# Values kept by pairs of heads, values and keys stored two tiles at a time, in buffers that share memory

## The chip, the cores and the metric

One Trainium2 chip, all 8 cores, one program on each. A core has TensorE (PE; its weight loads are listed as PEld), VectorE (DVE), ScalarE (ACT), GpSimd (POOL) and SyncE (SP, which here issues most DMAs), an on-chip memory of 128 partitions, and 16 DMA engines between it and the chip's main memory (HBM). The metric is the device time in microseconds of the slowest core.

## What is computed

One layer of a hybrid encoder on 2048 tokens of width 1024. After an RMS norm one input projection feeds three branches; here the first two matter:

```python
y_mla = mla_branch(cq, ckv, kpe, ...)   # 8 heads, keys of 64 + 32 (rotary), values of 64
y_fox = fox_branch(fq, fk, fv, ff, ...) # 8 heads, keys and values of 64, forget gates
y_s5 = s5_branch(s5u, ...)              # diagonal state space, 32 groups
# in each attention: softmax(q k^T * scale + mask) v, over all earlier keys
merged = sigmoid(m_mla) * o_mla + sigmoid(m_fox) * o_fox + sigmoid(m_s5) * o_s5
return x + merged @ w_out
```

All inputs and the output are float32.

## The kernel before

Every product of float32 values runs as three products of rounded parts: a value is split into a "lead" (its rounding to float32r) and a "rest" (what is left), and lead x lead, lead x rest and rest x lead are added. So each key and value exists twice, as lead and as rest.

A core owns 256 of the 2048 tokens as queries and needs keys and values of all. It computes them itself. The program has four stages, each with its own buffers:

1. `own_side` (up to about 190 us): projections of the core's own tokens, queries, gates, the state space's parameters; stored to scratch in HBM.
2. `key_side` (to about 723 us): a loop over 16 tiles of 128 tokens. PE projects a tile into four banks (l: low rank, rotary key, forget gate; k; v; u), turns normed keys, and expands the low-rank part into keys and values of the MLA branch (`up0`, `up1`). ACT writes the leads, DVE the rests, POOL the rest of x. The results go to scratch: `fv`, `mv` (values of fox and MLA), `fk`, `mn`, `mp` (keys of fox, MLA's 64 and 32 rotary rows), `u`.
3. `attend` (to about 1190 us): 16 heads, first the 8 of fox, then the 8 of MLA. For each SP loads keys, queries and values; PE finds the row maximum (`window`), scores (`score`), ACT takes the exponentials, PE weighs the values (`weigh`). The state space runs in between, a step of it per block of scores.
4. `merge`: gates, GLU, branch products, output projection.

What sets the order around the change:

- Key side, SP's loop (L786 to L806), for tile t: load xT and x_tok of tile t + 2, then wait for and issue the stores of fv(t), u(t), mv(t), fk(t), mn(t), mp(t). The last four are made while PE works on tile t + 1. All of them are on one queue, which each DMA engine works off in order.
- The buffer of each store (`fv_out`, ...) holds one tile; ACT's and DVE's next write to it waits for the store (`fv_stored`, `mv_stored`, ...). xT has two buffers, x_tok one.
- ACT's order in tile t: square of x(t + 1), which ends in rstd; copy of `l_ps` (`lora`, L959); mv lead of tile t - 1 (L975); copy of k; fk lead of t - 1; v lead (L990); leads of mn and mp of t - 1 (L938); u copy (L997); `lead_of_x` of tile t + 2 (L925), which waits for xT; copies of the expanded part (L1006). DVE's `low_rank` and PE's turn of the low-rank part (L886) need `lora`.
- Scratch of values is (head, partition, tile, 66): 64 columns and 2 of ones (zeros in the rest) whose product gives the sum of the weights. A store of one tile writes 66 floats at each place. Scratch of keys is (head, row, token); a store writes 128 floats at each place.
- Attention, SP's order (L1357 to L1375): keys(0), key_rows, values(0), keys(1), par, keys(2), values(1), w_glu, b_glu; then for every further head keys of two heads ahead and values of the next head, between them the Toeplitz blocks of the state space. Values have two buffers, one head each.
- `key_rows` are two rows (ones and the mask) that ACT copies under the MLA keys, from a buffer of its own. `w_glu` has its own memory during all of attention.

Of the kernel before, what the change touches and what calls it, by code (L numbers as in the profile page):

```python
# [22 lines left out]
P = 128  # L23
F32 = mybir.dt.float32
# [8 lines left out]
D = 1024  # L33
S = 2048
# [12 lines left out]
VH = HD + 2  # L47
GROUPS, GC, NS = 32, 16, 64
# [636 lines left out]
def key_side(nc, a, keep):  # L685
# [7 lines left out]
    with ExitStack() as ctx:  # L693
# [6 lines left out]
        junk = m.sb("junk", [P, D], BF16)  # L700
# [18 lines left out]
        fv_out = [m.sb(f"fv_{n}", [P, H, VH], F32R) for n in ("lead", "rest")]  # L719
        mv_out = [m.sb(f"mv_{n}", [P, H, VH], F32R) for n in ("lead", "rest")]  # L720
        fk_out = [m.sb(f"fk_{n}", [P, 4, P], F32R) for n in ("lead", "rest")]
        mn_out = [m.sb(f"mn_{n}", [P, 4, P], F32R) for n in ("lead", "rest")]
        mp_out = [m.sb(f"mp_{n}", [P, 2, P], F32R) for n in ("lead", "rest")]
# [7 lines left out]
        lf = w_raw[:, 0:4 * NT * H].rearrange("p (n c) -> p n c", n=4)  # L731
# [29 lines left out]
        with nc.Block() as block:  # L761
            @block.sync
            def _(sp):
# [22 lines left out]
                for t in range(NT):  # L786
                    tok = slice(t * P, (t + 1) * P)
# [7 lines left out]
                    sp.wait_ge(mv_rest, t + 1)  # L795
                    store_values(t, mv_out, ("mv_lead", "mv_rest"), mv_stored)
                    sp.wait_ge(f_split, t + 1)
                    for out, name in zip(fk_out, ("fk_lead", "fk_rest")):
                        sp.dma_start(a[name].rearrange("(j e) d t -> (e d) j t", e=2)[:, :, tok], out[:, :, :].bitcast(F32)).then_inc(f_stored, 16)
                    sp.wait_ge(n_split, t + 1)  # L800
                    for out, name in zip(mn_out, ("mn_lead", "mn_rest")):
                        sp.dma_start(a[name].rearrange("(j e) d t -> (e d) j t", e=2)[:, :, tok], out[:, :, :].bitcast(F32)).then_inc(n_stored, 16)
                    sp.wait_ge(p_split, t + 1)
# [107 lines left out]
            def _(act):  # L911
# [40 lines left out]
                for t in range(NT):  # L952
# [35 lines left out]
                    if t == 0:  # L988
                        act.wait_ge(consts, 6)
# [1205 lines left out]
```

## Time and profile before

| | |
|---|---|
| device time, median of 2 runs | 1277.29 us (1274.94 to 1279.64) |
| the profiled execution | 1276.98 us |
| its span on core 6, the slowest | 1275.3 us |
| spans of the other cores | 1231.6 to 1263.8 us |
| PE, PEld busy | 1025.7 us (80%), 834.1 us (65%) |
| DVE, ACT, POOL busy | 645.6 us (51%), 455.5 us (36%), 285.7 us (22%) |
| DMA packets | 150438, 172.98 MB, 74248 of them under 512 B |
| DMA queue of SP | share of 16 engines 69.2% |

The span is from the first to the last instruction of a core. A wait is idle time of an engine, put down to what ended it. A slice is a fortieth of the span, 31.9 us; its digits are tenths. The DMA share can be over 1, since packets of one engine overlap. All rows are of core 6 unless they say otherwise.

### The profile page before, as it was taken

Reading aid. Unit: us, or ns where it says so; the run is one execution under the profiler, and the core shown is the slowest. Engines: PE = TensorE matmul, PEld = TensorE weight load, DVE = VectorE, ACT = ScalarE, POOL = GpSimd, SP = SyncE. Lnnn points to the kernel's source line nnn. Section 1 sums busy time; section 2 is a strip of 40 time slices with the busy share of each in tenths; the row PEclk is TensorE's granted clock in tenths of the full one; section 3 lists DMA queues with packets and bytes.
Section 4 is the critical chain, followed back from the end, with each engine's and each line's share of the span. In section 5 each row is a group of like instructions: output and inputs, shape, how many; then the busy total and the mean of one; then the engine's idle time right before and its main releaser. Section 6 shows DMA issues by size and latency. Waiting matters only on the chain. (4 is left out here: it accounts for less than half of the span.)

```text
span 1275.3 us, 14152 instructions; the slowest of 8 cores (1231.6 to 1275.3 us)
## 1 busy us (share of the span) xinstructions
PE 1025.7 (80%) x5018; PEld 834.1 (65%) x5018; DVE 645.6 (51%) x1383; ACT 455.5 (36%) x803; POOL 285.7 (22%) x276
## 2 busy tenths in 40 slices
PE   3979856995589558848976069999999989889798
PEld 3857635884477446737755047777777878678677
DVE  3689537333333333324334333546364587988384
ACT  4467355322222222212233032333232354455441
POOL 2115621000000000000000133333333364553000
PEclk9989886997799778879988555565566597889799
DMA  7756756599899999989999973433244374751671
GB/s 205 245 154 212 246 174 217 123 77 96 126 148 88 89 116 138 100 103 132 140 101 95 156 213 112 89 89 89 56 105 106 80 157 128 173 153 52 235 259 50
DMA packets 150438, 172.98 MB, mean 136 GB/s; under 512 B 74248, under 2 KB 120720, under 8 KB 145440
## 3 DMA queue, kind: packets, MB, share of 16 engines
q1 hardware_dynamic: 146224, 157.22, 69.2%
q0 software_dynamic: 4144, 14.86, 4.0%
q8 instruction: 40, 0.66, 0.2%
q14 instruction: 30, 0.25, 0.1%
HBM read 116.67 MB, written 55.38 MB: 135 GB/s over the span
## 5 line engine op out<-in xcount | busy, mean ns | idle before, releaser
L1644 ACT ACTIVATE at_probs<-at_st 128x512 f32<-128x512 f32 (+1 forms) x96 | 50.5, 526 | 242.0 <-PE at_st L1514 127.9
L824 POOL TENSOR_TENSOR ke_x_rest<-key_xT,ke_x_lead 128x1024 fp32r<-128x1024 f32 x16 | 38.3, 2396 | 428.3 <-ACT ke_x_lead L925 428.3
L1740 DVE TENSOR_REDUCE at_chunk_max<-at_s 128x1 f32<-128x512 f32 x96 | 65.0, 690 | 133.8 <-PE at_s L1480 68.9
L1030 DVE TENSOR_SCALAR ke_stat<-ke_stat 128x1 f32<-128x1 f32 x16 | 2.4, 153 | 253.6 <-ACT ke_junk L930 253.6
L113 PE MATMUL ow_blk<-ow_w_rest,ow_x_lead 128*128 128x512 f32 (+1 forms) x176 | 72.6, 413 | 37.4 <-DVE ow_w_rest L508 37.4
L1510 PE MATMUL at_st<-at_q_rest,at_k_lead 64*128 64x128 f32 (+7 forms) x256 | 97.6, 381 | 1.5 <-DVEq L1754 1.5
L1512 PE MATMUL at_st<-at_q_lead,at_k_lead 69*128 69x128 f32 (+7 forms) x256 | 96.6, 377 | 0.0
L1529 PE MATMUL at_o<-at_p_lead,at_v_rest 128*66 128x256 f32 (+3 forms) x256 | 83.6, 335 | 3.0 <-DVE at_p_rest L1760 1.8
L1511 PE MATMUL at_st<-at_q_lead,at_k_rest 64*128 64x128 f32 (+7 forms) x256 | 85.6, 334 | 0.0
L1480 PE MATMUL at_s<-at_k_lead,at_q_lead 69*128 69x512 f32 (+1 forms) x96 | 50.6, 578 | 39.5 <-DMA at_q_rest<-scratch_q_rest 32.2
L1760 DVE TENSOR_TENSOR at_p_rest<-at_probs,at_p_lead 128x512 fp32r<-128x512 f32 (+1 forms) x96 | 76.1, 794 | 6.6 <-ACT at_p_lead L1645 5.1
L925 ACT ACTIVATE ke_x_lead<-key_xT 128x1024 fp32r<-128x1024 f32 x16 | 16.9, 1056 | 174.2 <-DMA key_xT<-in_xT 167.3
L508 DVE SCALAR_TENSOR_TENSOR ow_w_rest<-ow_w_raw,gain,ow_w_lead 128x512 fp32r<-128x512 f32 (+1 forms) x88 | 59.9, 744 | 36.0 <-ACT ow_w_lead L424 35.8
L1530 PE MATMUL at_o<-at_p_rest,at_v_lead 128*66 128x256 f32 (+3 forms) x256 | 73.3, 295 | 0.0
L1531 PE MATMUL at_o<-at_p_lead,at_v_lead 128*66 128x256 f32 (+3 forms) x256 | 73.2, 295 | 0.0
L1510 PEld LDWEIGHTS at_st<-at_q_rest,at_k_lead 64*128 64x128 f32 (+1 forms) x256 | 60.1, 235 | 19.8 <-issue 10.9
L1512 PEld LDWEIGHTS at_st<-at_q_lead,at_k_lead 69*128 69x128 f32 (+1 forms) x256 | 60.0, 235 | 16.8 <-issue 10.7
L114 PE MATMUL ow_blk<-ow_w_lead,ow_x_lead 128*128 128x512 f32 (+1 forms) x176 | 70.9, 403 | 0.0
L115 PE MATMUL ow_blk<-ow_w_lead,ow_x_rest 128*128 128x512 f32 (+1 forms) x176 | 70.6, 401 | 0.0
L424 ACT ACTIVATE ow_w_lead<-ow_w_raw,gain 128x512 fp32r<-128x512 f32 (+1 forms) x88 | 55.5, 694 | 41.2 <-DMA ow_w_raw<-in_w_own 28.5
L113 PEld LDWEIGHTS ow_blk<-ow_w_rest,ow_x_lead 128*128 128x128 f32 x176 | 35.8, 203 | 47.2 <-DVE ow_w_rest L508 26.6
L1511 PEld LDWEIGHTS at_st<-at_q_lead,at_k_rest 64*128 64x128 f32 (+1 forms) x256 | 64.8, 253 | 0.0
(402 smaller groups left out, 2826.6 us busy)
## 6 DMA issues: line engine op xcount, KB each, us to landing
ow_w_raw<-in_w_own SPq DMA_DIRECT2D x40, 512.0 KB, 6.4
me_w_raw<-in_w_mix SPq DMA_DIRECT2D x10, 1024.0 KB
key_xT<-in_xT SPq DMA_DIRECT2D x16, 512.0 KB, 8.2
ke_x_tok<-in_x SPq DMA_DIRECT2D x16, 512.0 KB
key_w<-in_w_key SPq DMA_DIRECT2D x24, 256.0 KB, 4.0
scratch_fv_lead<-ke_fv_lead SPq DMA_DIRECT2D x16, 264.0 KB, 13.4
scratch_fv_rest<-ke_fv_rest SPq DMA_DIRECT2D x16, 264.0 KB, 15.8
scratch_mv_lead<-ke_mv_lead SPq DMA_DIRECT2D x16, 264.0 KB, 8.4
```

The lines of the kernel that those rows point to most:

```text
L113: nc.tensor.matmul(out, v[0](k), w[1](k), start=first and k == 0, stop=False)
L114: nc.tensor.matmul(out, v[0](k), w[0](k), start=False, stop=False)
L115: ins = nc.tensor.matmul(out, v[1](k), w[0](k), start=False, stop=last and k == blocks - 1)
L508: ins = v.scalar_tensor_tensor(out=w_rest[:, n % RING, k, 0:width], in0=w_raw[:, n % RING, k, 0:width], scalar=gain[:, row:row + 1], in1=w ...
L1510: nc.tensor.matmul(out, kl[0:r, ks], qr[0:r, qs], start=True, stop=False)
L1511: nc.tensor.matmul(out, kr[0:r, ks], ql[0:r, qs], start=False, stop=False)
L1512: ins = nc.tensor.matmul(out, kl[0:f, ks], ql[0:f, qs], start=False, stop=not diagonal)
L1529: nc.tensor.matmul(out, v_rest[i % 2][:, kt, :], p_lead[:, n % RING, ps], start=kt == 0, stop=False)
L1530: nc.tensor.matmul(out, v_lead[i % 2][:, kt, :], p_rest[:, n % RING, ps], start=False, stop=False)
L1531: ins = nc.tensor.matmul(out, v_lead[i % 2][:, kt, :], p_lead[:, n % RING, ps], start=False, stop=kt == NT - 1)
L1740: v.tensor_reduce(chunk_max[r, i % 2, t, w:w + 1], s_ps[use % 2][r, :], AX.X, ALU.max).then_inc(s_out, 1)
L1760: tt(p_rest[:, n % RING, 0:cols], probs[:, n % RING, 0:cols], p_lead[:, n % RING, 0:cols].bitcast(F32), ALU.subtract).then_inc(rest_ready, 1)
```

## The change

Values are kept by pairs of heads. Scratch and buffers have (pair, partition, tile, 132): the first head of a pair has its two ones' columns in front of its 64 values, the second behind them, so that the 128 values of a pair stand together and each head still has 66 adjoining columns. The stores of fv, mv, fk, mn and mp are issued once for two tiles, in the turn of the odd one, from buffers that hold two tiles; the buffers' reuse waits for the store of the pair before. u is stored every tile. In attention SP loads the values of a pair of heads at once, twice as much every second head.

The larger buffers find room in memory that others have left: mn and mp in the raw weights' (guarded by a wait for the last split), the log gates in `junk`, key_rows in `probs` (guarded by a wait for ACT's copies; 2 rows are loaded instead of 32), one key buffer in the room of `w_glu`, which is now loaded in the last head's turn of SP, behind a wait for the last scores of head 13; `cos` and `sin` are given back after the key side.

```diff
-        fv_out = [m.sb(f"fv_{n}", [P, H, VH], F32R) for n in ("lead", "rest")]
-        fk_out = [m.sb(f"fk_{n}", [P, 4, P], F32R) for n in ("lead", "rest")]
-        mn_out = [m.sb(f"mn_{n}", [P, 4, P], F32R) for n in ("lead", "rest")]
+        fv_out = [m.sb(f"fv_{n}", [P, H // 2, 2, 2 * VH], F32R) for n in ("lead", "rest")]
+        fk_out = [m.sb(f"fk_{n}", [P, 4, 2, P], F32R) for n in ("lead", "rest")]
+        late = lambda lo, blocks: w_raw[:, lo:lo + blocks * 2 * P].bitcast(F32R).rearrange("p (j e t) -> p j e t", e=2, t=P)
+        mn_out = [late(0, 4), late(8 * P, 4)]
...
                 def store_values(t, out, names, stored):
                     for src, name in zip(out, names):
-                        sp.dma_start(a[name].rearrange("h p t d -> t p h d")[t], src[:, :, :].bitcast(F32)).then_inc(stored, 16)
+                        sp.dma_start(a[name].rearrange("j p t d -> p j t d")[:, :, t - 1:t + 1, :],
+                                     src[:, :, :, :].bitcast(F32)).then_inc(stored, 16)
+                def store_keys(t, out, names, heads, stored):
+                    tok = slice((t - 1) * P, (t + 1) * P)
+                    for src, name in zip(out, names):
+                        sp.dma_start(a[name].rearrange("(j e) d t -> (e d) j t", e=heads)[:, :, tok],
+                                     src[:, :, :, :].rearrange("p j e t -> p j (e t)").bitcast(F32)).then_inc(stored, 16)
...
                 for t in range(NT):
-                    tok = slice(t * P, (t + 1) * P)
                     if t + 2 < NT:
                         load_xT(t + 2)
                         load_tok(t + 2)
-                    sp.wait_ge(v_out, t + 1)
-                    store_values(t, fv_out, ("fv_lead", "fv_rest"), fv_stored)
+                    if t % 2:
+                        sp.wait_ge(v_out, t + 1)
+                        store_values(t, fv_out, ("fv_lead", "fv_rest"), fv_stored)
                     sp.wait_ge(u_copied, t + 1)
                     sp.dma_start(a["u"][t], u_out[:, :]).then_inc(u_stored, 16)
...
+                    if t % 2:
+                        sp.wait_ge(mv_rest, t + 1)
+                        store_values(t, mv_out, ("mv_lead", "mv_rest"), mv_stored)
+                        sp.wait_ge(f_split, t + 1)
+                        store_keys(t, fk_out, ("fk_lead", "fk_rest"), 2, f_stored)
+                        sp.wait_ge(n_split, t + 1)
+                        store_keys(t, mn_out, ("mn_lead", "mn_rest"), 2, n_stored)
+                        sp.wait_ge(p_split, t + 1)
+                        store_keys(t, mp_out, ("mp_lead", "mp_rest"), 4, p_stored)
...
                     act.wait_ge(v_done, t + 1)
-                    act.wait_ge(fv_stored, 32 * t)
+                    act.wait_ge(fv_stored, 32 * (t // 2))
...
+                    if t == 1:
+                        act.wait_ge(w_split, NP)
                     if t:
                         turned_leads(t - 1, nope)
...
-                def load_values(i):
-                    if i >= 2:
-                        sp.wait_ge(weighted, PB * (i - 1))
-                    x, h = heads[i]
+                def load_values(pair):
+                    if pair >= 2:
+                        sp.wait_ge(weighted, PB * 2 * (pair - 1))
+                    x, h = heads[2 * pair]
...
                 load_keys(0)
-                sp.dma_start(key_rows[MQ:P, :], a["key_rows"]).then_inc(rows_in, 16)
+                sp.dma_start(key_rows, a["key_rows"][0:full[0] - MQ, :]).then_inc(rows_in, 16)
                 load_values(0)
...
-                sp.dma_start(keep["w_glu"][:, :, :], a["s5_w_glu"]).then_inc(keep["glu_in"], 16)
...
-                    if b == LAG and i + 1 < NH:
-                        load_values(i + 1)
+                    if b == LAG and i % 2 == 0 and i + 2 < NH:
+                        load_values(i // 2 + 1)
+                    if n == NB_ - PB:
+                        sp.wait_ge(scored, PB * (NH - KB + 1))
+                        sp.dma_start(keep["w_glu"][:, :, :], a["s5_w_glu"]).then_inc(keep["glu_in"], 16)
...
+                    vl, vr = (v[i // 2 % 2][:, :, i % 2 * VH:(i % 2 + 1) * VH] for v in (v_lead, v_rest))
...
                 for b in range(KB):
-                    nc.scalar.activation(k_lead[b][MQ:P, :], key_rows[MQ:P, :], ACT.Copy).then_inc(mask_set, 1)
+                    nc.scalar.activation(k_lead[b][MQ:full[0], :], key_rows, ACT.Copy).then_inc(mask_set, 1)
+                act.wait_ge(mask_set, KB)
```

## Rows read from the trace of the kernel before

**Rows 1.** The table of cores, and the slices of the page (DMA).

```profile
core 2: 1263.8 us, clock 0.811
core 6: 1275.3 us, clock 0.803
DMA  7756756599899999989999973433244374751671
```

**Rows 2.** DMA of core 6 from 250 to 650 us: packets; issues with KB each.

```profile
DMA packets 88536, 46.08 MB, mean 115 GB/s; under 512 B 52918, under 2 KB 83654, under 8 KB 88516
scratch_fv_lead<-ke_fv_lead SPq DMA_DIRECT2D x12, 264.0 KB, 14.4
scratch_fk_lead<-ke_fk_lead SPq DMA_DIRECT2D x12, 256.0 KB, 10.9
```

**Rows 3.** Waits, 204 to 669 us: who, for whom, us, times, longest.

```profile
DVE ke_stat L1030 <- ACT ke_junk L930: 253.6, 14, 28.4
ACT ke_x_lead L925 <- DMA key_xT<-in_xT: 167.3, 13, 22.6
PE ke_l L886 <- DVE ke_ckv_n L1057: 59.8, 8, 13.5
ACT ke_fv_lead L990 <- DMA scratch_fv_rest<-ke_fv_rest: 10.1, 5, 3.4
```

**Rows 4.** L959; then stretches: length, PE, PEld, DVE, ACT, POOL, clock, DMA, GB/s.

```profile
L959 ACT ACTIVATE ke_lora<-ke_l,ke_rstd x16: 382/383/403, 204.2 to 668.9; 128x168 f32<-128x168 f32 x16
204.30:232.20 27.90, 21.61 (x95) 17.31 (x95) 16.85 (x42) 16.02 (x29) 2.38 (x1) 0.88 0.55 161
232.20:258.20 26.00, 26.00 (x132) 21.66 (x131) 11.11 (x37) 8.43 (x18) 2.40 (x1) 1.00 0.70 131
258.20:295.60 37.40, 29.46 (x148) 24.13 (x146) 11.05 (x37) 8.17 (x18) 2.34 (x1) 0.96 1.15 101
```

**Rows 5.** Timeline of core 7: start, duration, instruction, idle before.

```profile
586.72 0.38 ACT L959 ACTIVATE ke_lora<-ke_l,ke_rstd 128x168 f32<-128x168 f32 x1
593.12 0.36 SPq L774 DMA_DIRECT2D scratch_mv_lead<-ke_mv_lead  x1
607.27 1.06 ACT L925 ACTIVATE ke_x_lead<-key_xT 128x1024 fp32r<-128x1024 f32 x1 [5.10 <-DMA key_xT<-in_xT]
611.36 0.38 ACT L959 ACTIVATE ke_lora<-ke_l,ke_rstd 128x168 f32<-128x168 f32 x1
635.36 0.38 ACT L959 ACTIVATE ke_lora<-ke_l,ke_rstd 128x168 f32<-128x168 f32 x1
```

**Rows 6.** DMA: core 6, 424-434 us; core 7, 594-597, 597-603; core 6, 143-152.

```profile
DMA packets 1150, 0.46 MB, mean 46 GB/s; under 512 B 1059, under 2 KB 1059, under 8 KB 1150
DMA packets 2182, 0.59 MB, mean 198 GB/s; under 512 B 2076, under 2 KB 2182, under 8 KB 2182
DMA packets 2442, 1.21 MB, mean 202 GB/s; under 512 B 84, under 2 KB 2441, under 8 KB 2442
DMA packets 568, 3.37 MB, mean 374 GB/s; under 512 B 88, under 2 KB 88, under 8 KB 306
```

**Rows 7.** Timeline and DMA (732 to 752 us) of core 6 at the change of stage.

```profile
694.13 0.69 ACT L990 ACTIVATE ke_fv_lead<-ke_v,ke_rstd 128x512 fp32r<-128x512 f32 x1 [12.97 <-DMA scratch_fv_rest<-ke_fv_rest]
723.35 0.52 SPq L1343 DMA_DIRECT2D at_k_lead<-scratch_fk_lead  x1
DMA packets 1148, 4.85 MB, mean 243 GB/s; under 512 B 234, under 2 KB 414, under 8 KB 814
752.39 0.79 PE L1480 MATMUL at_s<-at_k_lead,at_q_lead 69*128 69x512 f32 x1 [7.24 <-DMA at_q_rest<-scratch_q_rest]
```

**Rows 8.** Attention, columns as in rows 4: core 6, core 1; load of w_glu.

```profile
735.50:1190.50 455.00, 427.02 (x2304) 348.48 (x2304) 274.33 (x489) 177.71 (x320) 181.11 (x131) 0.69 0.46 111
731.00:1145.00 414.00, 383.36 (x2303) 314.03 (x2303) 280.33 (x487) 177.24 (x320) 181.60 (x131) 0.78 0.51 123
w_glu<-in_s_w_glu SPq DMA_DIRECT2D x1, 1024.0 KB, 9.4
```

More of the change, by code:

```diff
@@ L838, in _ @@
                     for tile, value in zip(out, (1.0, 0.0)):
-                        src = ones[:, 0:2].unsqueeze(1).to_broadcast([P, H, 2])
-                        pool.tensor_scalar(tile[:, :, HD:], src, 0.0, value, ALU.mult, ALU.add).then_inc(consts, 1)
+                        flat = tile[:, :, :, :].rearrange("p j e n -> p (j e) n")
+                        src = ones[:, 0:EDGE].unsqueeze(1).to_broadcast([P, H, EDGE])
+                        for side in (slice(0, EDGE), slice(EDGE + 2 * HD, 2 * VH)):
+                            pool.tensor_scalar(flat[:, :, side], src, 0.0, value, ALU.mult, ALU.add).then_inc(consts, 1)
                 for t in range(1, NT):
@@ L936, in turned_leads, with value_lead @@
                     act.wait_ge(turned, t + 1)
-                    act.wait_ge(stored, 32 * t)
-                    nc.scalar.activation(out[0][:, :, :], ps[:, 0:blocks, :], ACT.Copy, scale=gain_[:, 0:1]).then_inc(lead, 1)
+                    act.wait_ge(stored, 32 * (t // 2))
+                    nc.scalar.activation(out[0][:, :, t % 2, :], ps[:, 0:blocks, :], ACT.Copy, scale=gain_[:, 0:1]).then_inc(lead, 1)
+                def value_lead(t):
+                    nc.scalar.activation(mv_out[0][:, :, t % 2, EDGE:EDGE + 2 * HD].rearrange("p j (h d) -> p j h d", h=2),
+                                         kv[:, :, NOPE:].rearrange("p (j h) d -> p j h d", h=2), ACT.Copy).then_inc(mv_lead, 1)
                 fox = (f_turned, f_ps, gain_f, fk_out, f_lead, f_stored, 4)
@@ L1098, in mla_key @@
                     dve.wait_ge(mv_lead, t + 1)
-                    tt(mv_out[1][:, :, 0:HD], kv[:, :, NOPE:], mv_out[0][:, :, 0:HD].bitcast(F32), ALU.subtract).then_inc(mv_rest, 1)
+                    lead, rest = (x[:, :, t % 2, EDGE:EDGE + 2 * HD].rearrange("p j (h d) -> p j h d", h=2) for x in mv_out)
+                    tt(rest, kv[:, :, NOPE:].rearrange("p (j h) d -> p j h d", h=2), lead.bitcast(F32), ALU.subtract).then_inc(mv_rest, 1)
                 def rest_of(t, part):
@@ L1245, in attend @@
         m = Mem(nc, ctx, "at")
-        k_lead, k_rest = ([m.sb(f"k_{n}{b}", [P, S], F32R) for b in range(KB)] for n in ("lead", "rest"))
+        GLU_BUF = (NH - KB) % KB
+        k_lead = [m.sb(f"k_lead{b}", [P, S], F32R) for b in range(KB)]
+        k_rest = [keep["k_in_glu_room"] if b == GLU_BUF else m.sb(f"k_rest{b}", [P, S], F32R) for b in range(KB)]
         q_lead, q_rest = ([m.sb(f"q_{n}{b}", [P, OWN], F32R) for b in range(KB)] for n in ("lead", "rest"))
-        v_lead, v_rest = ([m.sb(f"v_{n}{b}", [P, NT, VH], F32R) for b in range(2)] for n in ("lead", "rest"))
-        key_rows = m.sb("key_rows", [P, S])
+        v_lead, v_rest = ([m.sb(f"v_{n}{b}", [P, NT, 2 * VH], F32R) for b in range(2)] for n in ("lead", "rest"))
         probs = m.sb("probs", [P, RING, CH])
         p_lead, p_rest = (m.sb(f"p_{n}", [P, RING, CH], F32R) for n in ("lead", "rest"))
+        key_rows = probs[MQ:full[0], :, :].rearrange("p n c -> p (n c)")
         chunk_max = m.sb("chunk_max", [P, 2, OT, 2 * OT])
@@ L2109, in build @@
         with ExitStack() as front:
+            for name in ("cos", "sin"):
+                keep[name] = front.enter_context(nc.sbuf_tensor(name, [P, NT + OT, HALF], F32))
             keep["key_xT"] = front.enter_context(nc.sbuf_tensor("key_xT", [P, 2, KD, P], F32))
```

80 lines of the change are left out of this document (36 added, 44 removed).

## The prediction

> **What bounds the kernel now.** I read first the table of cores: they end within a few per cent of each other, core 6 last with 1275.3 us, core 2 close behind [rows 1]. Then the slices of the page, which cut the span into three stages: the own side up to about 190 us, the key side up to 723 us, attention and merge behind it. Through the key side the DMA digit stands at 9 [rows 1]. Full queues mean bytes or pieces, so I looked at packets next: from 250 to 650 us there are 88536 of them, 52918 under 512 B, for 46.08 MB or 115 GB/s [rows 2]. That is many small pieces. The issue list says whose: value stores of 264 KB from 128 partitions and 8 heads, 264 B a piece, and key stores of 256 KB in 128 x 4 pieces, 512 B each [rows 2].
>
> Does the DMA set the pace, or is it only busy? The waits of the stage answer: ACT waits 167.3 us, in 13 tiles, for the load of xT before it can split x; DVE waits 253.6 us for the square of x behind it; PE 59.8 us for the normed low-rank part that comes from there [rows 3]. SP's order explains it: the load of xT for tile t + 2 is issued behind all stores of tile t - 1 and drains behind them. I measure a tile from one copy of l_ps (L959) to the next: 16 of them start between 204.2 and 668.9 us, so 15 gaps take 464.7 us, 31.0 each. The second gap has PE busy for all of 26.0 us at full clock; the third takes 37.4 us, with the DMA share at 1.15 [rows 4]. Core 7 shows two undisturbed gaps in a row, 586.72, 611.36, 635.36: 24.6 and 24.0 us [rows 5]. I take 24.3 us as what a tile costs when the DMA doesn't hold it up.
>
> How a late xT becomes a long gap is seen in the same rows: mv is issued 6.4 us after the tile's start (593.12), ACT ends its wait for xT at 607.27, and 4.1 us later, behind the kv copies and the square, the next tile starts [rows 5]. So a gap is the landing of xT + 4.1 us, or 24.3 if that is more.
>
> **The change, part by part.** *Stores by two tiles.* The bytes stay the same. A value piece becomes 2 x 132 x 4 = 1056 B (a quarter as many), a key piece 1024 B (half as many). All but u goes out in the odd tile's turn of SP's loop. So in an even turn SP passes from the store of u straight to the loads for the next tile, and these find no stores ahead: I price every second gap at 24.3 us.
>
> The other gap has it all. Ahead of its xT lie mv with 1056 KB, fk 1024, mn 1024, mp 512, and xT itself has 512: 4128 KB = 4.23 MB. (The fv pair and u, 1.3 MB, go out in the middle of the tile before and have more than 10 us to drain.) At what rate? 264 B pieces went at 46 GB/s in a bad stretch and at 198 in a good one, 512 B pieces at 202 GB/s, and the stores of the own side, whose pieces are mostly of 2 KB and more, at 374 GB/s [rows 6]. 1 KB lies between the last two and nearer to the first of them: I take 250 GB/s, with 202 and 374 as bounds. Then 16.9 us for the bytes, 6.4 ahead of them, 1 for starting and landing (an estimate: core 7's 2.38 MB took 14.15 us in [rows 5], where the good rates of [rows 6] give 11.8; half of the rest), 4.1 behind: 28.4 us. A pair takes 52.7. The first gap, 27.9 us, in which weights are still split [rows 4], stays; with seven pairs 396.8 us against 464.7, so 67.9 us less. Bounds: at 374 GB/s the gap sinks to the floor of 24.3, 29 us less again; at 202 it takes 32.4, 28 us more.
>
> One row speaks against half of the change. The 512 B pieces of the keys already ran at 202 GB/s, over four times the values' bad stretch [rows 6]. The Trainium skill ("DMA: Bandwidth & Descriptors", Specifications) puts the smallest transfer for line rate at 512 B and has shorter ones read, modified and written; by it the values alone gain. With the keys' 2.62 MB still at 202 GB/s an even gap is 2.5 us longer and the sum, an estimate, some 1225 us instead of the one below.
>
> *Reuse of the buffers.* Slot 0 is written again one tile after its pair's store, as every tile is today; slot 1 never waits. Today ACT waits 10.1 us in this stretch before fv_lead for its store [rows 3]. Twice the bytes at over twice the rate are no later: 0. Should the rate not come, ACT stands there with the leads of mn and mp and the copy of u queued behind, and PE waits for all three; at most what the wait of today is again, 10 us.
>
> *The tail.* From the last tile's start (668.92) to the first load of attention (723.35) are 54.5 us [rows 4, 7], 13.0 of them an ACT wait on the old fv store [rows 7]. Without the backlog the last mv store goes out about 28 us in (20.5 to the kv copies, as on core 7, and some 7.5 of small DVE work). But it is a pair now, and with fk, mn and mp 3616 KB = 3.70 MB follow at once: 14.8 us, 1 to start, 3 for landing and barrier, 47 in all. So 7.5 us less; at the bounds of the rate 12 or 4.
>
> *Attention's start.* PE's first window waits for keys(0), which don't move. keys(1) lie behind key_rows and values(0): 256 + 2 x 528 KB before, 16 + 2 x 1056 after. 816 KB more at the 243 GB/s of that stretch is 3.4 us, and PE does wait there, 7.24 us at 752.39 [rows 7]: + 3.4. Later the values come every second head, a pair ahead, at a DMA share of 0.46 [rows 8], hidden; a pair late by its added 1.08 MB would cost 4.4 us each time.
>
> *w_glu* is loaded in the last head's turn of SP, behind the Toeplitz store and load of the last group and a wait for head 13's scores; behind it in SP stands nothing but the block's end. It took 9.4 us to land; a head lasts 28 us in the mean (455 / 16), and all keys are loaded by then [rows 8]. 0; uncovered 9.4 us, in front of the GLU product.
>
> *At nothing:* four more small fills on POOL, which does one subtraction a tile here; ACT's wait for its own mask copies, which it has issued just before; mn and mp in the weights' memory, guarded by splits that ended a tile before; the ones' columns on the other side of every second head; values read at a stride of 132, still 66 columns a matmul. Uncovered, none is more than a microsecond.
>
> Sum: 1275.3 - 67.9 - 7.5 + 3.4 = 1203.3 us, plus 1.7 between span and device time (1276.98 in this execution): **1205 us**. The median of the runs shown, 1277.29, is 0.3 above this execution.
>
> **Rivals.**
> *The stores are bound by bytes, not by pieces (slower).* Then the stage's 115 GB/s [rows 2] stays. The loaded gap becomes 6.4 + 1 + 36.8 + 4.1 = 48.3 us, and the other can't sink under 24.3 to make up for it: a pair takes 72.6 against today's 62.4, seven times, the tail is 10 us longer, the start 3.4: **1362 us**. Against it: core 7 passed 2.38 MB (mv, fk, mn, mp, xT) in the 14.15 us from 593.12 to 607.27, 168 GB/s with gaps, and big pieces ran at 374 [rows 5, 6]. It decides under 162 GB/s (33.3 MB in seven gaps and the tail, which may last 205 us); under 185 GB/s less than 2% is won.
>
> *Only the values' bad stretches go by bytes.* From 424 to 434 core 6 moved 1059 small pieces in 10 us, 46 GB/s [rows 6]. If that is a price by piece, the 1024 pieces of a pair's mv stores take 9.7 us instead of 4.3 in a bad stretch; of the first gaps shown one in two is long, so 3.5 x 5.4 = 19 us, 1224, inside my range. If by byte, 1.08 MB take 23.5: 3.5 x 19.2 = 67 us, **1272 us**, no change.
>
> *Value pieces don't join over the two tiles,* 528 B each: half way from 46 to 198 GB/s for 1.08 MB, 4.5 us in each of seven gaps: **1237 us**. Against: of the 88516 packets under 8 KB, 4862 have 2 KB or more [rows 2], some 370 a tile, which is one each for the 128 rows of xT, of x and of u; the eight runs of an xT row do join.
>
> *Attention draws another clock.* It is PE-bound: PE busy 427 of 455 us on core 6 at a granted clock of 0.69, the mean of its levels of 1.2 and 2.4 GHz, while core 1 needs 414 us at 0.78 for the same matmuls [rows 8]. Whatever sets it is not touched, but the stage starts at another moment. If the slowest core draws as core 1 does, **1164 us**; if it draws as much worse, **1246 us**. That cores 2 and 6 both lie high [rows 1] makes it unlikely that all eight are lucky.
>
> **How the numbers follow.** The forecast, 1171 to 1237 by itself, 0.72. Attention better 0.08, worse 0.05; 528 B pieces 0.04; the bad stretches by bytes 0.05; all by bytes 0.04; 0.02 for what I don't see, counted as faster. Faster by over 2%, under 1252 (2% is about what a measurement of this kernel tells from no change), is then 0.91, within 2% 0.05, slower 0.04. The range takes both bounds of the rate and the nearer part of both draws: 1165 to 1240.
>
> **What would show it.** Right: the tile starts alternate, about 24 and 28 us; ACT's 167 us for xT shrink to 60 or less and fall in every second gap; packets under 512 B nearly vanish; the key side ends near 650 us on all cores. Wrong: loaded gaps over 38 us (bytes); packets of 528 B (no joining); ACT waiting for fv stores (reuse); keys(1) more than 10 us later against the stage's start; the time from attention's first load to the end, 552 us on core 6, changed by more than 30.

## The result, and the profile after

| | before | after |
|---|---|---|
| device time, median | 1278.61 us (10 runs, 1269.43 to 1285.97) | 1142.04 us (11 runs, 1133.34 to 1180.55) |
| ratio | 1 | 0.892 (95%: 0.888 to 0.896) |
| the profiled execution | 1276.98 us | 1135.03 us |
| its slowest core | core 6, 1275.3 us | core 5, 1133.3 us |

The kernel is 10.8% faster. 1205 us was forecast, with a range that ended at 1165; the sign was right and the gain was nearly twice the one forecast. Ratios, here and below, leave out executions in a slower state, in which one die shows a lower granted clock, so they differ from the quotient of the medians by up to 0.6%. All rows of after are of core 5, the slowest.

The page: busy time, the slices, and the packets of the whole span.

```profile
PE 994.5 (88%) x5018; PEld 815.8 (72%) x5018; DVE 651.0 (57%) x1383; ACT 456.0 (40%) x803; POOL 287.7 (25%) x280
PE   2979982799999999999816999999999897897888
PEclk9989986899999999999955556756565978988899
DMA  7746594526356346265177325323633755622961
DMA packets 77177, 172.72 MB, mean 152 GB/s; under 512 B 7162, under 2 KB 49538, under 8 KB 70162
```

The bytes are those of before; the packets are half as many, and of those under 512 B a tenth is left. The 9s of the key side have moved: they stood in the line of the DMA [rows 1] and stand in PE's now. In the key loop the DMA's digits go up and down, from 2 to 6.

DMA from 250 to 518 us, nearly the whole key loop, answering to [rows 2]:

```profile
DMA packets 33943, 44.92 MB, mean 168 GB/s; under 512 B 1552, under 2 KB 29200, under 8 KB 33925
scratch_fv_lead<-ke_fv_lead SPq DMA_DIRECT2D x6, 528.0 KB, 3.4
scratch_fk_lead<-ke_fk_lead SPq DMA_DIRECT2D x6, 512.0 KB, 4.9
```

A store of twice the bytes lands in 3.4 us instead of 14.4.

Waits from 203 to 541 us, answering to [rows 3]:

```profile
DVE ke_stat L1046 <- ACT ke_junk L940: 116.9, 14, 13.0
ACT ke_x_lead L935 <- DMA key_xT<-in_xT: 29.7, 6, 5.6
ACT ke_fv_lead L1004 <- PE ke_v L116: 17.6, 8, 2.2
```

ACT still waits for xT in each of the six turns that have the stores of a pair ahead of it, 5.6 us at most, but PE waits for nothing that comes of it: the group of the low-rank part (59.8 us before) isn't in the list. ACT's wait before `fv_lead` is for PE and no longer for a store.

The tile starts (`lora`, now L973), and stretches in the columns of [rows 4]: the first four gaps, the 14 gaps behind the first (in the kernel before on core 6, then in the changed one), the stretch from the last tile to attention, and attention with the merge.

```profile
L973 ACT ACTIVATE ke_lora<-ke_l,ke_rstd x16: 383/402/403, 202.9 to 540.5; 128x168 f32<-128x168 f32 x16
202.90:230.40 27.50, 21.92 (x96) 17.50 (x95) 16.75 (x41) 16.04 (x29) 2.33 (x1) 0.88 0.51 161
230.40:252.40 22.00, 22.00 (x114) 18.41 (x114) 11.22 (x36) 8.27 (x18) 2.35 (x2) 1.00 0.26 88
252.40:279.20 26.80, 26.80 (x135) 22.28 (x134) 11.23 (x36) 8.28 (x18) 2.26 (x2) 1.00 0.64 208
279.20:296.50 17.30, 17.30 (x94) 14.59 (x93) 11.05 (x36) 8.07 (x18) 2.51 (x2) 1.00 0.33 108
232.20:668.90 436.70, 336.98 (x1583) 273.67 (x1582) 154.79 (x503) 112.63 (x234) 30.88 (x13) 0.87 1.07 113
230.40:540.50 310.10, 309.40 (x1584) 258.23 (x1584) 156.01 (x503) 113.05 (x236) 31.16 (x14) 1.00 0.50 163
540.00:581.00 41.00, 22.39 (x109) 17.96 (x107) 22.86 (x80) 13.04 (x23) 0.37 (x3) 0.80 0.38 130
581.00:1133.00 552.00, 496.04 (x2616) 404.87 (x2616) 330.66 (x542) 207.34 (x347) 186.75 (x139) 0.72 0.48 126
```

The loop is bound by PE: 309.40 us busy of 310.10, at full clock. Before, the same number of matmuls kept PE busy for 336.98 us of 436.70, at a mean granted clock of 0.87. So of the 126.6 us by which these 14 gaps got shorter, 99 were idle time of PE, and the other 27.6 went with the clock, on which the prediction put no price. The gaps alternate, 26.8 and 17.3 us. xT still comes late in the loaded turn and moves the start of `lora`, but in both gaps PE is busy to the last hundredth. The matmul counts say what alternates: 135 in the one, 94 in the other. `lora` starts when ACT gets to it, and PE meanwhile works ahead or behind; a tile has (135 + 94) / 2 = 114.5 matmuls, which take 44.1 / 2 = 22.05 us.

The change of stage (SP, ACT and PE of the timeline):

```profile
540.46 0.40 ACT L973 ACTIVATE ke_lora<-ke_l,ke_rstd 128x168 f32<-128x168 f32 x1 [2.10 <-PE ke_l L116]
564.56 0.36 SPq L777 DMA_DIRECT2D scratch_mv_lead<-ke_mv_lead  x1
580.63 0.52 SPq L1363 DMA_DIRECT2D at_k_lead<-scratch_fk_lead  x1
610.61 0.80 PE L1501 MATMUL at_s<-at_k_lead,at_q_lead 69*128 69x512 f32 x1 [8.67 <-DMA at_q_rest<-scratch_q_rest]
```

With these rows the gain of the profiled executions, 1275.3 - 1133.3 = 142.0 us, is divided:

| stretch | before | after | difference | forecast |
|---|---|---|---|---|
| to the first tile's start | 204.2 | 202.9 | -1.3 | 0 |
| first to last tile's start | 464.7 | 337.6 | -127.1 | -67.9 |
| last tile's start to attention's first load | 54.4 | 40.2 | -14.3 | -7.5 |
| from there to the end | 552.0 | 552.7 | +0.7 | +3.4 |

59 of the 70 us that the sum misses are in the loop: seven pairs of tiles, 44.3 us each in the mean where 52.7 were forecast. Only six of the pairs alternate. The second gap and the last are 22.0 us each and make the seventh, since the last pair's stores have no xT behind them.

The division is that of the two slowest cores. The other cores of before had shorter loops and longer tails (443.9 to 455.5 us and 58.0 to 68.6 us), which add up to 507 to 519 us on all eight; after, the two add up to 377 to 381. From attention's first load to the end all cores took 512 to 552 us before and 512 to 553 after. That load was issued at 577.5 to 587.9 us in the trace of the changed kernel and its repetition below; the forecast had the key side end near 650.

### The profile page after: what moved, and what is told of

The parts are those of the page before. It is cut to its first block and busy times, and to the rows that moved or that the text cites. A ratio compares the mean times of both kernels' runs of the same rounds, so it can differ in the third digit from the quotient of the medians.

```text
span 1133.3 us, 14061 instructions; the slowest of 8 cores (1094.7 to 1133.3 us)
## 1 busy us (share of the span) xinstructions
PE 994.5 (88%) x5018; PEld 815.8 (72%) x5018; DVE 651.0 (57%) x1383; ACT 456.0 (40%) x803; POOL 287.7 (25%) x280
## 5 line engine op out<-in xcount | busy, mean ns | idle before, releaser
L1666 ACT ACTIVATE at_probs<-at_st 128x512 f32<-128x512 f32 (+1 forms) x96 | 50.6, 527 | 236.8 <-PE at_st L1535 127.1
L1531 PEld LDWEIGHTS at_st<-at_q_rest,at_k_lead 64*128 64x128 f32 (+1 forms) x256 | 59.8, 234 | 19.6 <-issue 10.5
L1533 PEld LDWEIGHTS at_st<-at_q_lead,at_k_lead 69*128 69x128 f32 (+1 forms) x256 | 59.8, 233 | 16.7 <-issue 10.4
L425 ACT ACTIVATE ow_w_lead<-ow_w_raw,gain 128x512 fp32r<-128x512 f32 (+1 forms) x88 | 55.6, 695 | 40.2 <-DMA ow_w_raw<-in_w_own 23.9
L114 PEld LDWEIGHTS ow_blk<-ow_w_rest,ow_x_lead 128*128 128x128 f32 x176 | 35.7, 203 | 45.2 <-DVE ow_w_rest L509 23.7
L114 PE MATMUL ke_v<-ke_w_rest,ke_x_lead 128*128 128x512 f32 x128 | 53.0, 414 | 4.6 <-DVE ke_w_rest L1041 4.6
L1532 PE MATMUL at_st<-at_q_lead,at_k_rest 96*128 96x256 f32 (+7 forms) x176 | 56.9, 324 | 0.0
L114 PE MATMUL ke_k<-ke_w_rest,ke_x_lead 128*128 128x512 f32 x128 | 51.7, 404 | 5.9 <-DVE ke_w_rest L1041 5.9
```

Of the source, the lines that this page charges most:

```text
L114: nc.tensor.matmul(out, v[0](k), w[1](k), start=first and k == 0, stop=False)
L1531: nc.tensor.matmul(out, kl[0:r, ks], qr[0:r, qs], start=True, stop=False)
L1532: nc.tensor.matmul(out, kr[0:r, ks], ql[0:r, qs], start=False, stop=False)
L1533: ins = nc.tensor.matmul(out, kl[0:f, ks], ql[0:f, qs], start=False, stop=not diagonal)
```

## The experiments

The theory: the DMA set the pace through pieces under 512 B; with them gone the stage is PE's, so what small pieces add is all that can bring it back. Rivals: the number of pieces, whatever their size (then 528 B or 512 B pieces would cost as much more); the storing by two tiles, which leaves every second load of xT a free queue; the place of the loads in SP's order, behind the stores. The experiments ran on three chips, four kernels on each; each ratio is against the kernel before on the same chip. The kernel before took 1227.44 us (7 runs) on the chip of values_264, values_528, keys_512 and values_264_keys_512; 1232.57 (11 runs) on that of per_tile, changed_again, ballast_2mb and keys_first_short_tail; 1227.26 (7 runs) on that of mv_264, fv_264, before_loads_first and before_again. The changed kernel itself ran on the chip of the result (1142.04 us) and on the second of these (1138.31 us). Where a run on another chip is set against it, it is against these two times.

### Values cut into pieces of 264 B again (values_264)

```diff
+                        for e in range(2):
+                            for lo, hi in ((0, VH), (VH, 2 * VH)):
+                                sp.dma_start(a[name].rearrange("j p t d -> p j t d")[:, :, t - 1 + e, lo:hi],
+                                             src[:, :, e, lo:hi].bitcast(F32)).then_inc(stored, 16)
```

Everything else is the changed kernel's: pairs of tiles, keys of 1024 B, buffers, loads.

> The changed kernel with one thing undone: each value store of a pair of tiles is issued as four stores (two tiles, two heads), so that its pieces are 264 B again; layout, timing of the stores by pairs of tiles and key pieces of 1024 B stay. Theory 'pieces': the 264 B pieces held the key side up; most of the gain goes, some 1220 us (pair of tiles 55 us instead of 44.2, packets back to about 126000). Theory 'order': what freed the loop is that in every second turn the loads find no stores ahead; then the time stays within 2% of the changed kernel, 1142 us, and pairs stay near 44.2.

Measured: 1319.11 us, ratio 1.071 (1.066 to 1.076), slower than the kernel before. The profiled execution took 1335.94 us, 1.3% over the median; on its core 5 the gaps are 27.2, 22.0, then 47 to 53 and 19 in turn. Its waits to 720 us, and its DMA from 250 to 500 us with the share in 40 slices:

```profile
ACT ke_x_lead L937 <- DMA key_xT<-in_xT: 171.6, 6, 30.6
PE ke_l L898 <- DVE ke_ckv_n L1075: 116.7, 6, 21.4
DMA  9999999930899999999621999999999309999999
DMA packets 44338, 25.35 MB, mean 101 GB/s; under 512 B 33423, under 2 KB 41895, under 8 KB 44327
```

The cut alone gives back more than the whole gain, some 180 us over the changed kernel. The expectation had the kind right and the size wrong by 100 us: a pair of tiles takes some 70 us, not 55. Storing by two tiles makes small pieces worse: the loaded turn takes 50 us and the other didn't sink under 18, in which the queue stands empty (the 3, the 0). A loaded gap near 48 us is what the prediction's rival of bytes described; it took the small pieces to get there.

### Values in pieces of 528 B (values_528), keys in pieces of 512 B (keys_512)

values_528 has one store for each tile of the pair; keys_512 does the same with the keys and leaves the values at 1056 B.

```diff
+                        for e in range(2):
+                            sp.dma_start(a[name].rearrange("j p t d -> p j t d")[:, :, t - 1 + e, :],
+                                         src[:, :, e, :].bitcast(F32)).then_inc(stored, 16)
...
+                        for e in range(2):
+                            at = slice((t - 1 + e) * P, (t + e) * P)
+                            sp.dma_start(a[name].rearrange("(j e) d t -> (e d) j t", e=heads)[:, :, at],
+                                         src[:, :, e, :].bitcast(F32)).then_inc(stored, 16)
```

> The changed kernel with each value store issued tile by tile: pieces of 528 B (a pair of heads, one tile) instead of 1056. Tells whether the pairing of heads alone would do. Theory 'below 512 B alone is dear': as the changed kernel, 1142 us within 1%. Theory 'every halving pays': 10 to 20 us slower.

> The changed kernel with the key stores of a pair of tiles issued tile by tile, pieces of 512 B instead of 1024, values at 1056 B. Theory 'pieces below 512 B alone are dear' (the Trainium skill, DMA: Bandwidth & Descriptors, Specifications): no change from 1142 us, within 1%. Theory 'every halving pays': the burst of 3.7 MB ahead of xT runs at 200 GB/s instead of 346, xT lands 4 to 6 us later in every second gap; PE has slack of a few us there, so 1142 to 1170 us.

Measured: 1157.14 us, ratio 0.941 (0.937 to 0.946), and 1149.33 us, ratio 0.936 (0.932 to 0.940). Core 0's loaded gaps are 28.0 to 28.7 us with 528 B and 26.9 to 27.8 with 512 B keys, where the changed kernel has 26.3 to 27.2; the other gap stays near 17.3. (Core 4 of values_528, its slowest, has two pairs of 51 to 52 us.) So halving the values' pieces to 528 B costs 1.3 to 1.7%, and halving the keys' to 512 B up to 1%, against the changed kernel on other chips. The rates in a dense stretch of core 5 of three kernels, 512 B keys (363 to 366 us), 528 B values (398 to 401) and, in values_264, 264 B (343 to 352):

```profile
DMA packets 1764, 0.87 MB, mean 288 GB/s; under 512 B 75, under 2 KB 1764, under 8 KB 1764
DMA packets 1669, 0.86 MB, mean 285 GB/s; under 512 B 48, under 2 KB 1669, under 8 KB 1669
DMA packets 1875, 0.48 MB, mean 53 GB/s; under 512 B 1875, under 2 KB 1875, under 8 KB 1875
```

Of 512 and 528 B 588 and 556 packets go through in a microsecond, of 264 B 208. The price is neither by piece nor by byte: in these stretches a piece of half the size takes nearly three times as long. The rival of the number of pieces falls: it allows what 528 B cost, not the 180 us of 264 B. Where a piece begins makes no such difference either, as 528 B pieces begin at multiples of 528 B and 512 B pieces at multiples of 512 B, and both run alike. No size between 264 and 512 B was run. The Trainium skill ("DMA: Bandwidth & Descriptors", Specifications) names 512 B as the smallest transfer for line rate, with a read-modify-write below. The runs agree at 528 B against 264 B (285 against 53 GB/s), and in part at 512 B against 1 KB, with 288 GB/s against the 346 shown below; no run here shows the read-modify-write.

### The pieces of before in the timing of after (values_264_keys_512)

Both edits together: every piece has the size it had before, and only the two-tile order and the buffers are new.

> Both undone: pieces of the kernel before, stores still issued by pairs of tiles. Theory 'pieces': slower than either alone, 1240 to 1300 us, and if the burst by pairs hurts with slow pieces, above the kernel before (1278). Theory 'order': within 2% of 1142 us.

Measured: 1307.83 us, ratio 1.065 (1.062 to 1.069); loaded gaps 44 to 51 us, the others 18 to 20. Expected were 1240 to 1300 us. Storing by two tiles, without the longer pieces, loses 6.5%. Keys of 512 B add nothing here.

### Only mv, only fv at 264 B (mv_264, fv_264)

The four stores of values_264, for one of the two value stores alone.

> The changed kernel with only the mv stores in 264 B pieces (they go out at the head of the burst that xT of every second gap waits behind). All values at 264 B cost about 170 us. Theory 'place': these are the ones ahead of xT, so most of the 170 us comes from here, 1240 us or more. Theory 'amount': half of the pieces, half of the loss or less, 1180 to 1225 us.

> The changed kernel with only the fv stores in 264 B pieces (they go out in the middle of the odd tile, xT already loaded, some 10 us before the burst). Theory 'place': 1.08 MB at 50 to 80 GB/s takes 14 to 20 us, so it runs on into the burst by up to 10 us, 30 to 70 us in all: 1170 to 1210. Theory 'amount': as much as mv alone.

Measured: 1262.15 us, ratio 1.033 (1.022 to 1.043), for mv; 1195.93 us, ratio 0.980 (0.972 to 0.988), for fv. Most pairs of gaps are 61 to 63 us with mv cut, 50 to 54 with fv cut, some 70 with both, 44.3 with neither: about 17.5, 8 and 26 us more, so the two add up. mv costs twice what fv does for the same pieces. That is what 'place' forecast for both runs: mv is issued ahead of xT in the loaded turn, while fv starts to drain in the middle of the tile before. mv's burst on core 7 of mv_264, 326 to 344 us:

```profile
DMA packets 4285, 1.15 MB, mean 64 GB/s; under 512 B 4222, under 2 KB 4285, under 8 KB 4285
```

1.15 MB in 18 us; at the 346 GB/s of 1 KB pieces (below) they would take 3.3. The difference, 14.7 us, is most of the 17.5. The rate of short pieces isn't a fixed one, though: the same 264 B pieces ran at 198 GB/s for 3 us in a late tile of before [rows 6]. What decides between the two no run here takes apart.

### Stores issued every tile, with long pieces (per_tile)

```diff
-                    if t % 2:
-                        sp.wait_ge(mv_rest, t + 1)
-                        store_values(t, mv_out, ("mv_lead", "mv_rest"), mv_stored)
+                    sp.wait_ge(mv_rest, t + 1)
+                    store_values(t, mv_out, ("mv_lead", "mv_rest"), mv_stored)
```

and so for fv, fk, mn and mp: SP's order of before, pieces of 528 B (a pair of heads, one tile) and 512 B. A buffer's reuse waits for the store of the tile before, as in the kernel before.

> The changed kernel with every store issued for each tile again, in the order of the kernel before: pieces of 528 B (pair of heads, one tile) and 512 B, the loads of every tile behind the stores of the last one. It tells the pairing of heads alone from the pairing of tiles. Theory 'pieces': with no piece under 512 B the key side is PE-bound, pairs of tiles near 44.2 us, 1140 to 1160 us. Theory 'order': loads behind stores in every tile keep most of the old loss, over 1200 us.

Measured: 1147.47 us, ratio 0.935 (0.927 to 0.943), against 0.922 (0.911 to 0.933) for the changed kernel on the same chip (next section): 9 us apart, under 1%. The gaps on core 5 are 22.2 to 23.7 us in every tile after the second but the last, which is 17.3. Waits (203 to 541 us) and DMA (250 to 518 us) of core 5:

```profile
ACT ke_x_lead L933 <- DMA key_xT<-in_xT: 67.1, 13, 6.4
DMA packets 60307, 43.62 MB, mean 163 GB/s; under 512 B 2432, under 2 KB 55680, under 8 KB 60288
```

So keeping the values by pairs of heads gives the gain without the storing by two tiles, and the rival of the two-tile order falls. The buffers' new places and the loads of attention are in this run as well; short pieces in the order of every tile with all the rest of the change were not run. That the rest alone brings nothing is seen in values_264_keys_512, but in the two-tile order only. ACT's wait for xT is still there in 13 tiles, and it costs little: a wait of 5 us in ACT fits under PE's 22 us.

### The changed kernel once more, and with ballast (changed_again, ballast_2mb)

The second stores 2.1 MB more, to scratch that nobody reads, ahead of xT in each odd turn but the last.

```diff
                         store_keys(t, mp_out, ("mp_lead", "mp_rest"), 4, p_stored)
+                        for e in range(4 if t < NT - 1 else 0):
+                            sp.dma_start(a["ballast"][4 * (t // 2) + e], up_lead[:, :].bitcast(F32)).then_inc(laden, 16)
```

> The changed kernel itself, beside the variants of this call on the same chip. The kernel before took 1227 us on the chip of the earlier variants and 1279 on the first. If the key side of the changed kernel is bound by PE on any chip, this stays at 1135 to 1150 us whatever the kernel before takes; if it is still bound by DMA, it moves with the kernel before by several per cent.

> The changed kernel with four more stores of 512 KB each (4 KB pieces, into scratch that nobody reads) put between the mp stores and the load of xT in each odd turn of SP but the last: 2.1 MB, some 6 us at 346 GB/s, by which xT and x_tok land later in every second gap. Theory of the prediction (a gap is the landing of xT + 4.1 us, no part of a delay is regained): 7 x 6 = 42 us slower. Theory 'PE runs ahead' (a late start of a tile is regained in the next gap as long as PE has matmuls that don't need the low-rank part, 14 us of them): the next gap can't shrink under 17.3, so only what exceeds the slack costs; 5 to 30 us slower, PE waiting at the turn of the low-rank part in every second tile.

Measured: 1138.31 us, ratio 0.922 (0.911 to 0.933), and 1185.14 us, ratio 0.967 (0.954 to 0.980). The ratio of the changed kernel differs from that of the result; its time hardly does (1138 and 1142 us on these two chips). It is the kernel before that depends on the chip, 1279 us on one and 1227 to 1233 on the others. Waits of core 5 with ballast, 203 to 541 us, and a light and a loaded gap in the columns of [rows 4]:

```profile
ACT ke_x_lead L939 <- DMA key_xT<-in_xT: 59.3, 5, 13.3
PE ke_l L900 <- DVE ke_ckv_n L1077: 15.2, 5, 3.9
288.00:307.00 19.00, 13.55 (x64) 11.22 (x65) 11.05 (x38) 8.16 (x18) 2.38 (x1) 0.82 0.28 98
307.00:341.00 34.00, 33.14 (x163) 27.12 (x161) 11.09 (x36) 8.20 (x17) 2.39 (x1) 1.00 0.73 225
```

PE waits for the low-rank part again, and the pair of gaps is 51 to 55 us instead of 44. Nothing was left in reserve: 2.1 MB take some 6 us at the rate of long pieces, and each of the six pairs got 7 to 11 longer, 46.8 us in the whole kernel. That is the 42 us of the prediction's theory and more; the 5 to 30 of the other one, by which PE's work ahead takes up part of the delay, were wrong. Part of what is over the 6 us stands in the light gap: PE is idle for 5.5 of its 19.0 us, at a granted clock of 0.82, and in the changed kernel it was 17.3 us long at 1.00. The loaded gap follows the landing of xT as the prediction had it; what it had wrong is where the floor lies.

### The loads ahead of the stores (before_loads_first)

The kernel before, with xT and x_tok loaded a turn earlier, behind the store of u and ahead of mv, fk, mn and mp.

```diff
-                    if t + 2 < NT:
-                        load_xT(t + 2)
-                        load_tok(t + 2)
...
                     sp.dma_start(a["u"][t], u_out[:, :]).then_inc(u_stored, 16)
+                    if t + 3 < NT:
+                        load_xT(t + 3)
+                        load_tok(t + 3)
```

> The kernel before with one edit in SP's loop of the key side: the loads of xT and x_tok for tile t + 3 are issued behind the store of u(t) and ahead of the stores of mv, fk, mn and mp of tile t, not behind them. Pieces stay 264 and 512 B. Theory 'amount': the DMA's time for all the small pieces (share over 1 in the long gaps) sets the tile; SP's order moves the wait from xT to the buffers' stores: within 2% of the kernel before on this chip. Theory 'place': what held ACT is only that xT drains behind the stores; then the gaps fall to 23 to 25 us and the time to 1150 to 1180 us.

Measured: 1196.76 us, ratio 0.981 (0.974 to 0.989). Waits of core 4 (204 to 595 us), its DMA from 250 to 560 us with the share in 40 slices:

```profile
ACT ke_fv_lead L993 <- DMA scratch_fv_rest<-ke_fv_rest: 116.1, 13, 13.9
DVE ke_st_m L1094 <- DMA scratch_mv_rest<-ke_mv_rest: 17.9, 8, 4.1
DMA  9999999999999999979979999999999999999999
DMA packets 84346, 43.60 MB, mean 141 GB/s; under 512 B 50651, under 2 KB 79719, under 8 KB 84327
q1 hardware_dynamic: 84327, 43.35, 114.0%
```

The wait for xT is gone and stands at the store buffers instead: the queue works almost without a pause. The first gaps are 22.0 us, PE's own time, until the backlog has grown; from then on they swing between 20 and 33 on most cores. The loop takes 370 to 392 us on the eight cores, against 413 to 421 in before_again. In the whole kernel the order alone is worth 2% (0.974 to 0.989), and per_tile, with the order of before and long pieces, has 6.5%.

### The kernel before on that chip (before_again)

Unchanged, for its trace beside the last three.

> The kernel before, for its trace on this chip. It took 1279 us on the first chip and 1227 and 1233 on two others. If its key side is bound by what the small pieces take, the difference of 50 us lies there: gaps of 27 to 28 us instead of 31, the other stages as long as on the first chip.

Measured: 1221.88 us. Core 6, waits from 203 to 617 us and DMA from 250 to 600:

```profile
ACT ke_x_lead L925 <- DMA key_xT<-in_xT: 127.2, 13, 15.6
PE ke_l L886 <- DVE ke_ckv_n L1057: 30.1, 6, 6.3
DMA packets 88920, 45.94 MB, mean 131 GB/s; under 512 B 53376, under 2 KB 84096, under 8 KB 88901
```

131 GB/s where [rows 2] has 115, and 413 to 421 us from first to last tile on the eight cores (416 on core 2, the slowest) instead of 444 to 465 (465 on the slowest), most of the 55 us between the two executions. The chain of waits is the same.

### A shorter tail (keys_first_short_tail)

The changed kernel with the last two tiles stored each by itself, and keys(1) loaded ahead of values(0).

```diff
-                    if t % 2:
+                    if t % 2 or t >= NT - 2:
...
                 load_keys(0)
...
-                load_values(0)
                 load_keys(1)
+                load_values(0)
```

> The changed kernel with two repairs: at the start of attention keys(1) are loaded ahead of values(0), and the last two tiles of the key side are stored tile by tile, so that half of the last 3.7 MB leaves a tile earlier. By the sums of the prediction 3.4 us at attention's start and some 5 us in the tail: 6 to 9 us faster than the changed kernel, which the scatter of attention's clock may hide; in the profile the first load of attention 5 us earlier against the last tile's start, and PE's second wait for keys gone or shorter.

Measured: 1131.70 us, ratio 0.923 (0.916 to 0.930), not told from the changed kernel's. Both repairs are seen in the trace: the tail is 37 us instead of 40 on all cores, and on core 1 PE's wait for keys(1), 8.67 us in the changed kernel, is gone; the window behind it starts 23.1 us behind attention's first load instead of 30.0. Together that is less than attention's clock does to the slowest core.

## Why the prediction was wrong

**The bound, right.** Small pieces fill the queue, xT lands late behind them, the low-rank part and PE wait for it. Nearly all of this went: PE's 59.8 us to none, ACT's 167.3 to 29.7.

**The failed step: "I take 24.3 us as what a tile costs when the DMA doesn't hold it up".** A tile costs 22.05 us. The two gaps of core 7 weren't undisturbed: at the end of the first, ACT had waited 5.10 us for xT [rows 5], and in the stretches of these two gaps in core 7's trace of before (columns of [rows 4]),

```profile
586.70:611.40 24.70, 18.94 (x90) 15.58 (x91) 11.05 (x36) 8.23 (x19) 2.44 (x2) 0.86 0.90 151
611.40:635.40 24.00, 23.13 (x119) 19.17 (x118) 11.05 (x36) 8.06 (x19) 2.30 (x1) 1.00 0.87 151
```

PE is idle for 5.8 us of the one, at a clock of 0.86. A gap between two copies of ACT isn't a tile of PE's work either: 90 and 119 matmuls stand in these two, 132 in the 26.0 us of [rows 4], while the 14 gaps of before have 1583, 113 each. From the trace of before alone the floor comes out as 26.0 x 113 / 132 = 22.3 us.

**The same step, "I price every second gap at 24.3 us".** A floor under each gap by itself is wrong: PE's queue of work evens the two out. The light gap sank to 17.3 us, since PE had done in the long one what would have stood in the short one; the floor holds for the pair, 44.1 us. Measured are 44.3 a pair in the mean, 8.4 less than the 52.7 of the forecast, in seven pairs 59 us of the 70 missed. "With seven pairs" was one loaded gap too many as well, since six loads of xT stand behind a burst; by the forecast's own terms that is 4.1 us.

**The loaded gap, 28.4 us: 26.8 measured.** Not because its terms were right. 250 GB/s was too low; in a dense stretch of 1 KB pieces (526 to 530 us) stands

```profile
DMA packets 1356, 1.39 MB, mean 346 GB/s; under 512 B 32, under 2 KB 1356, under 8 KB 1356
```

and with 346 the working gives 12.2 + 6.4 + 1 + 4.1 = 23.7 us for the gap. The third gap in ACT's timeline:

```profile
252.50 0.40 ACT L973 ACTIVATE ke_lora<-ke_l,ke_rstd 128x168 f32<-128x168 f32 x1
275.90 1.06 ACT L935 ACTIVATE ke_x_lead<-key_xT 128x1024 fp32r<-128x1024 f32 x1 [4.77 <-DMA key_xT<-in_xT]
279.30 0.38 ACT L973 ACTIVATE ke_lora<-ke_l,ke_rstd 128x168 f32<-128x168 f32 x1
```

The landing of xT, 23.4 us in, and 3.4 us more are the gap: the rule of the prediction, with 3.4 for 4.1. That landing is 3.8 us later than 6.4 + 12.2 + 1. The same trace shows two reasons. The bytes don't flow without a break: SP issues the stores of mn only 14.0 us in, when their rests are written, and the queue has run empty by then, for some 1.4 us (the issue, and DMA from 266 to 268 us; 671 to 690 packets went in each 2 us before):

```profile
266.48 0.36 SPq L783 DMA_DIRECT2D scratch_mn_lead<-key_w  x1
DMA packets 220, 0.22 MB, mean 111 GB/s; under 512 B 4, under 2 KB 220, under 8 KB 220
```

And 4.83 MB, not 4.23, have moved by 276 us, with transfers that were issued behind this xT among them; 0.6 MB at 346 GB/s are 1.7 us. PE is busy through all of it, so it costs nothing; the ballast showed that it has nothing to spare. That ACT waits for xT in every second gap only, as forecast, held.

**The lower end of the range** put both gaps at the floor of 24.3 us, 29 us less than the forecast; with the true floor it would have been 2 x 22.05 a pair, 60 less. The range was too high because the rate was given bounds and the floor none.

**The clock, not in the sum.** 27.6 us of the loop's gain came from PE at full clock instead of 0.87, as worked out above. The floor of 24.3 us had part of the old clock in it (0.86 in the first of its gaps).

**The tail, 47 us: 40.2.** mv was issued 24.1 us behind the tile's start (forecast 28), and 3.70 MB at 346 GB/s are 10.7 us, not 14.8.

**Attention's start, +3.4: under 1.** PE's wait for keys(1) ended 29.98 us behind the first load (610.61 - 580.63); before 29.04 (752.39 - 723.35, [rows 7]). From the first load to the end nothing changed (+0.7 us), with w_glu's late load in it, so pricing that edit at nothing fits; so does the reuse of the buffers, where ACT's wait is no longer for a store.

**The rivals.** *Bytes, not pieces:* fell, 346 GB/s against the 162 from which it decides. *Bad stretches by bytes:* neither it nor its opposite; 264 B went slowly through whole bursts (64 and 53 GB/s), and the bursts of longer pieces shown here had no such stretch. *528 B pieces, 1237 us:* they do join, and had they not, 1157 us: "half way from 46 to 198" was taken between two rates of 264 B pieces, and 528 B ran at 285. *The rule on 512 B of the Trainium skill ("DMA: Bandwidth & Descriptors", Specifications),* by which the values alone gain: right in kind, since keys_512 and the changed kernel are 1% apart; the 1225 us worked out beside it suffered from the same floor. *Attention's clock:* the spans of after lie between 1094.7 and 1133.3 us, with mean clocks of 0.866 and 0.836, a spread as before; from attention's first load to the end it moved nothing between the kernels.

## What to carry to other kernels

Look at the size of the pieces of a store before its bytes, and lay scratch out so that pieces have 512 B or more, the sizes that ran fast here: the pairing of heads without the storing by two tiles came within 1% of the changed kernel's time, while batching the same short pieces by two tiles made the kernel 6.5% slower. When a bound is taken away, the gain ends at the next engine's bound, so work that one out from its busy time over a counted amount of its own work (matmuls a tile, at full clock), and not from gaps that look quiet; give that floor bounds of its own in the range. TensorE, once it stops waiting, may also get its clock back, as here; that is a term of the sum. A wait on an engine that feeds the bound one costs only what is left of it over the bound's own time.

## What the runs showed of the hardware

- Stores from 128 partitions, all eight cores running the program: 53 to 64 GB/s in bursts of 264 B pieces, 285 to 288 with 512 and 528 B, 346 with 1 KB. In these bursts a 264 B piece took longer than one of 1 KB: 208 to 238 packets a microsecond against 339. At best 264 B pieces ran at 198 GB/s, for 3 us.
- The time of the kernel with short pieces depends on the chip (1278.61 us on the first, 1227 to 1233 on three others; 115 GB/s in the key side on the first, 131 on the last); that of the one without moved by 0.3% where the other moved by 3.6% (1142.04 and 1138.31 us, on the chips of 1278.61 and 1232.57). Why the chips differ stays open.
- Where PE waits in the key side, it also loses clock. In values_264_keys_512 the end of a loaded turn of core 5, and the light turn behind it, look like this:

```profile
295.00:300.00 5.00, 0.00 (x0) 0.00 (x0) 0.00 (x0) 1.44 (x2) 0.30 (x1) 0.50 0.95 264
302.00:321.00 19.00, 13.45 (x65) 11.06 (x66) 11.26 (x38) 8.41 (x19) 2.43 (x2) 0.74 0.58 54
```

PE waits some 17 us (102.3 us in six waits). In the wait the granted clock is 0.50, the level of 1.2 GHz, and in the light turn it is 0.74 in the mean, between that level and 2.4 GHz; in the changed kernel, where PE hardly waits, it stood at 1.00 through the loop. Waits are no condition for a lower clock, though: core 7 of before_loads_first, PE busy throughout, ran at 0.81, and its tiles took 25.1 us instead of 22.0.

```profile
288.00:564.00 276.00, 276.00 (x1242) 236.82 (x1241) 123.72 (x396) 91.65 (x187) 26.32 (x11) 0.81 1.24 145
```
